# Five split weight pairs ahead in place of four, with 33 load slots in place of 35, in a fused decoder layer

### What is the reference?

```
def decoder_layer(x, pool_hist, conv_hist, start, attend, lp):
    h = rmsnorm(x, lp['g_mix_pre'])
    proj = h @ lp['w_in']                       # 2048 -> 4096: u, q, k, v
    ...
    pooled = pool_mix(u, pool_hist, start, lp['w_pool'], lp['pool_scale'])
    attn = attend(q, k, v)...                   # causal / paged block-sparse, 8 heads
    mix = jnp.concatenate([pooled, attn], axis=-1) @ lp['w_out']
    x = x + rmsnorm(mix, lp['g_mix_post'])
    f, new_conv = conv_ffn(rmsnorm(x, lp['g_ffn_pre']), conv_hist, lp['w_gate'], lp['w_up'],
                           lp['conv_w'], lp['conv_b'], lp['w_down'])
    x = x + rmsnorm(f, lp['g_ffn_post'])

def conv_ffn(h, conv_hist, w_gate, w_up, conv_w, conv_b, w_down):   # D_FF = 5632
    gt = h @ w_gate
    ext = jnp.concatenate([conv_hist.astype(gt.dtype), gt], axis=1)
    c = conv_b
    for j in range(CONV_W):
        c = c + ext[:, j:j + L] * conv_w[j]
    f = jax.nn.gelu(c, approximate=True) * (h @ w_up)
    return f @ w_down, ext[:, L:]
```

### What was edited?

From pair WIDE (the start of the third feed-forward stage) on, the ring of split halves has five places in place of four, so the splits run five pairs ahead of TensorE. The fifth high half takes the place of the load slot `q_slot`, the fifth low half that of the load slot over the table constants (`tables`), so 33 load slots are left. The plan of slots (`lo_at`) is told of the earlier splits. At pair WIDE - 1 two pairs are split at once.

```diff
--- before.py
+++ after.py
@@ -91,6 +91,9 @@
 P_FFN = P_MIX + KT * NN // 2
 PAIRS = P_FFN + NCH * (KT + CT * NN // 2)
 
+WIDE = P_FFN + KT
+assert WIDE % RING == 0
+
 
 H_OWN = 7
 
@@ -196,7 +199,9 @@
         home = [v_slots, page, v_slots, page, page, None, page, None]
 
         gpre_sb = sb("gpre_sb", [P, 2 * KT])
+        c_base = nc.sbuf_base
         cst = sb("cst", [P, C_ALL])
+        fifth_lo = at("fifth_lo", [P, 2 * NB], c_base, C_ROPE + 2, F32R)
         ident = cst[:, C_IDENT:C_IDENT + P]
         pscale = cst[:, C_PSCALE:C_PSCALE + NH]
         valid = cst[0:ROWS, C_VALID:C_VALID + 1]
@@ -220,7 +225,7 @@
         rope_a = sb("rope_a", [P, HEADS_PER, 32])
         rope_b = sb("rope_b", [P, HEADS_PER, 32])
         sb("q_rest", [P, CT * ROWS + 2 * NB - (nc.sbuf_base - q_base) // 4])
-        q_slot = at("q_slot", [P, 2 * NB], q_base, CT * ROWS)
+        fifth_hi = at("fifth_hi", [P, 2 * NB], q_base, CT * ROWS, F32R)
         p_base = nc.sbuf_base
         pT_dec = sb("pT_dec", [P, PAGES, HC])
         u_sb = at("u_sb", [ROWS, NB], p_base, 0)
@@ -245,8 +250,6 @@
         w_slots |= {("a", i): a_reg[:, 4096 + i * 2 * NB:4096 + (i + 1) * 2 * NB] for i in range(4)}
         w_slots |= {("kT", i): a_reg[:, i * 2 * NB:(i + 1) * 2 * NB] for i in range(4)}
         w_slots |= {("v", i): v_slots[:, i] for i in range(QUAD)}
-        w_slots["q", 0] = q_slot[:, :]
-        w_slots["tables", 0] = cst[:, C_ROPE:C_ROPE + 2 * NB]
         raw_in = {slot: sem("raw_in_%s%d" % slot) for slot in w_slots}
         xT_first = sem("xT_first")
         xT_loaded = [sem(f"xT_loaded{i}") for i in range(8)]
@@ -421,7 +424,22 @@
 
         def lo_at(s):
 
-            return s - RING + 1.5
+            return s - RING + (1.5 if s <= WIDE + RING else 0.5)
+
+        def halves(s):
+
+            j = s % RING if s < WIDE else (s - WIDE) % (RING + 1)
+            return (w_hi[:, j], w_lo[:, j]) if j < RING else (fifth_hi[:, :], fifth_lo[:, :])
+
+        def used_before(s):
+
+            return s - RING if s < WIDE + RING else s - RING - 1
+
+        def splits_at(s):
+
+            if s + RING < WIDE + RING - 1:
+                return (s + RING,)
+            return (s + RING, s + RING + 1) if s == WIDE - 1 else (s + RING + 1,)
 
         def group_at(s):
 
@@ -439,8 +457,6 @@
         joins |= {("a", 0): AT[5, 6] + 1, ("a", 3): AT[5, 4] + 1.2, ("a", 1): P_MIX + 1, ("a", 2): P_MIX + 1}
         joins |= {("kT", i): P_MIX + 2 * (NH - 3) + 2 for i in range(4)}
         joins |= {("v", i): P_MIX + 2 * NH + 2.5 for i in range(4)}
-        joins["q", 0] = P_MIX + 2 * (NH - 3) + 2
-        joins["tables", 0] = P_MIX + 2 * (NH - 3) + 3
         free_at, loads, slot_of = dict(joins), {slot: [] for slot in w_slots}, []
         for s in range(PAIRS):
             usable = [slot for slot in w_slots if s < PAIRS - len(w_slots) or slot[0] != "a"]
@@ -483,10 +499,8 @@
                 elif group == "a":
                     sp.wait_ge(*complete["oT_dec"])
                     sp.wait_ge(vn_stored, 16)
-                elif group in ("kT", "q"):
+                elif group == "kT":
                     sp.wait_ge(*complete[("s", NH - 1)])
-                elif group == "tables":
-                    sp.wait_ge(masked, NH)
                 elif group == "v":
                     sp.wait_ge(*complete[("o", NH - 1)])
                     sp.wait_ge(v_stored, 16)
@@ -530,7 +544,8 @@
             def weights(s):
 
                 pe.wait_ge(lo_ready, s + 1)
-                return [(w_hi[:, s % RING, e * NB:(e + 1) * NB], w_lo[:, s % RING, e * NB:(e + 1) * NB]) for e in range(2)]
+                hi, lo = halves(s)
+                return [(hi[:, e * NB:(e + 1) * NB], lo[:, e * NB:(e + 1) * NB]) for e in range(2)]
 
             def product(out, hi, lo, w, first, last):
                 pe.matmul(out, hi, w[0], start=first, stop=False)
@@ -846,8 +861,8 @@
                 arrived, turn_no, slot = raw_slot(s)
                 act.wait_ge(arrived, 16 * (turn_no + 1))
                 if s >= RING:
-                    act.wait_ge(pair_used, s - RING + 1)
-                act.activation(w_hi[:, s % RING], slot, ACT.Copy).then_inc(hi_ready, 1)
+                    act.wait_ge(pair_used, used_before(s) + 1)
+                act.activation(halves(s)[0], slot, ACT.Copy).then_inc(hi_ready, 1)
 
 
             act.dma_start(gpre_sb[:, :], gpre).then_inc(gpre_in, 16)
@@ -1084,7 +1099,8 @@
                         act.activation(root[:, :], var[:, :], ACT.Sqrt)
                     if (i == 7 and stage == "gate" and c > 0) or (stage, c, i) == ("up", 0, 1):
                         evict_gate(c)
-                    split_hi(s + RING)
+                    for ahead in splits_at(s):
+                        split_hi(ahead)
                     s += 1
                     if (stage, c) == ("gate", 0) and i + 3 < KT // 2:
                         split_rows_hi(i + 3)
@@ -1114,7 +1130,8 @@
                 if s >= PAIRS:
                     return
                 dve.wait_ge(hi_ready, s + 1)
-                dve.tensor_tensor(w_lo[:, s % RING], raw(s), w_hi[:, s % RING].bitcast(F32), ALU.subtract).then_inc(lo_ready, 1)
+                hi, lo = halves(s)
+                dve.tensor_tensor(lo, raw(s), hi.bitcast(F32), ALU.subtract).then_inc(lo_ready, 1)
 
             dve.memset(ones[:, :], 1.0)
             dve.memset(q_blk[:, :], 0.0)
@@ -1431,7 +1448,8 @@
                         add_residual(i + 4)
                     if (stage, c) == ("gate", 0) and i + 3 < KT // 2:
                         split_rows_lo(dve, i + 3)
-                    split_lo(s + RING)
+                    for ahead in splits_at(s):
+                        split_lo(ahead)
                     s += 1
                     up = activated_at(stage, c)
                     if up is not None and i == 3:
```

### Where does the old version spend its time?

One profiled execution on the slowest core, in us unless ns is written; L12 is line 12 of the kernel. 1 busy time (PEld: TensorE's weight loads), 2 busy tenths in 40 slices (PEclk: granted clock), 3 DMA queues, 4 the chain that ended last, 5 costly groups with the idle time before them and its releaser, 6 DMA issues.

```text
span 753.3 us, 9998 instructions; the slowest of 8 cores (747.1 to 753.3 us)
## 1 busy us (share of the span) xinstructions
PE 719.4 (96%) x3572; PEld 466.3 (62%) x3572; DVE 554.1 (74%) x592; ACT 474.0 (63%) x605; POOL 173.8 (23%) x165
## 2 busy tenths in 40 slices
PE   5999999999999999997899999999999999999885
PEld 4677776877766766664455565656566565655453
DVE  4944159333572136878899999999999999999796
ACT  6912137433473135886777787787877787776664
POOL 0004218032114200000013505234150504223140
PEclk9999999999999998998999999999999999999998
DMA  8951629499667999899999999999999999999991
GB/s 261 311 204 56 224 87 294 143 307 339 229 200 249 331 338 316 280 293 340 333 330 335 326 333 333 326 334 329 331 329 330 329 326 337 325 330 334 323 322 43
DMA packets 59432, 215.43 MB, mean 286 GB/s; under 512 B 7085, under 2 KB 7085, under 8 KB 59046
## 3 DMA queue, kind: packets, MB, share of 16 engines
q1 hardware_dynamic: 53848, 194.49, 78.7%
q0 software_dynamic: 5392, 20.29, 8.4%
q10 hardware_dynamic: 144, 0.02, 0.0%
HBM read 213.43 MB, written 1.34 MB: 285 GB/s over the span
## 4 chain that ended last, share of the span: by engine, by line
PE 75%; DVE 9%; DMA 8%; ACT 3%; DVEq 2%; issue 2%; ACTq 0%; SPq 0%
PE ps L536 23%; PE ps L538 22%; PE ps L537 22%; DVE w_lo L1117 5%; DMA w_raw<-pairs 3%; DMA region_v<-pairs 2%; DMA cst<-pairs 2%; ACT w_hi L850 2%; PE ps L569 2%; PE ps L627 1%; PE ps L658 1%; PE ps L802 1%; PE ps L701 1%; DVE col L1264 1%; PE ps L695 1%
## 5 line engine op out<-in xcount | busy, mean ns | idle before, releaser
L1117 DVE TENSOR_TENSOR w_lo<-w_raw,w_hi 128x1024 fp32r<-128x1024 f32 x136 | 171.8, 1280 | 133.2 <-ACT w_hi L850 118.9
L850 ACT ACTIVATE w_hi<-w_raw 128x1024 fp32r<-128x1024 f32 x136 | 143.4, 1058 | 148.2 <-PE ps L538 133.9
L536 PE MATMUL ps<-w_hi,h_hi 128*70 128x512 f32 x352 | 140.6, 399 | 4.7 <-DVEq L420 2.3
L536 PE MATMUL ps<-w_hi,hT 128*128 128x512 f32 (+1 forms) x320 | 129.1, 403 | 10.7 <-DVE w_lo L1117 10.7
L538 PE MATMUL ps<-w_hi,h_lo 128*70 128x512 f32 x352 | 139.2, 396 | 0.0
L537 PE MATMUL ps<-w_lo,h_hi 128*70 128x512 f32 x352 | 139.1, 395 | 0.0
L538 PE MATMUL ps<-w_hi,hT 128*128 128x512 f32 (+1 forms) x320 | 126.7, 396 | 0.0
L537 PE MATMUL ps<-w_lo,hT 128*128 128x512 f32 (+1 forms) x320 | 126.4, 395 | 0.0
L1117 DVE TENSOR_TENSOR w_lo<-h_reg,w_hi 128x1024 fp32r<-128x1024 f32 x79 | 100.8, 1291 | 12.5 <-ACT w_hi L850 10.1
L850 ACT ACTIVATE w_hi<-h_reg 128x1024 fp32r<-128x1024 f32 x79 | 82.8, 1057 | 21.0 <-PE ps L538 14.9
L1117 DVE TENSOR_TENSOR w_lo<-region_a,w_hi 128x1024 fp32r<-128x1024 f32 x61 | 80.8, 1350 | 5.8 <-ACT w_hi L850 4.2
(11 more groups left out here) (209 smaller groups left out, 899.6 us busy)
## 6 DMA issues: line engine op xcount, KB each, us to landing
w_raw<-pairs SPq DMA_DIRECT2D x136, 512.0 KB
h_reg<-pairs SPq DMA_DIRECT2D x79, 512.0 KB, 18.8
region_a<-pairs SPq DMA_DIRECT2D x61, 512.0 KB, 18.8
region_k<-pairs SPq DMA_DIRECT2D x36, 512.0 KB, 18.3
region_v<-pairs SPq DMA_DIRECT2D x32, 512.0 KB, 18.8
q_slot<-pairs SPq DMA_DIRECT2D x8, 512.0 KB, 19.0
cst<-pairs SPq DMA_DIRECT2D x8, 512.0 KB, 18.2
region_a<-xT SPq DMA_DIRECT2D x7, 516.0 KB, 15.1
```

Source lines behind the costliest of these rows:

```text
L536: pe.matmul(out, hi, w[0], start=first, stop=False)
L850: act.activation(w_hi[:, s % RING], slot, ACT.Copy).then_inc(hi_ready, 1)
L1117: dve.tensor_tensor(w_lo[:, s % RING], raw(s), w_hi[:, s % RING].bitcast(F32), ALU.subtract).then_inc(lo_ready, 1)
```

### What were the times without the change?

| | us |
|---|---|
| Executions: median (lowest to highest) | 796.5 (755.1 to 806.66) |
| The profiled execution's own time / its span | 755.12 / 753.3 |
| Spans of the eight cores | 747.1 to 753.3 |
| PE / DVE / ACT busy over the span | 719.4 / 554.1 / 474.0 |
| DVE low halves from w_raw, mean of one | 1.280 |
| ACT high halves from w_raw, mean of one | 1.058 |
| PEld waiting for DVE w_lo, 330 to 750 us | 19.9 (44 times, longest 2.1) |
| Load of a pair into q_slot, issue to landing, median | 19.0 |

### What was expected?

The prediction took the weight loads, not the depth of the split, to set the end, with gain 0. It summed 755.1 + 1.5 (two slots fewer) + 1.6 (later f_lo) = 758.2 us, predicting 758 us, range 752 to 808 us.

### What happened to the run time?

Run time stayed within half a per cent, up by 0.31%.

| | us, or ratio |
|---|---|
| Changed kernel, median of 15 executions (lowest) | 757.88 (755.97) |
| Kernel before, median of 15 executions (lowest) | 769.5 (753.6) |
| Ratio of the times, 95% interval | 1.0031 [1.0018, 1.0043] |
| Spans of the eight cores, after | 753.1 to 756.1 |

The change costs 0.31%, some 2.3 us. The ratio leaves disturbed executions out, and several of those of the kernel before were disturbed; its two medians (796.5 of 3 and 769.5 of 15 executions) are therefore no base for the comparison, and its undisturbed executions lie at 753.6 to 755.4 us.

The account below looks back on a forecast made before the run.

Parts of the forecast that it names:

- the base of the forecast: Whole kernel: 758 us, built on 755.1 us; executions before lay between 755.1 and 806.66 us; chance of within 2% 0.90.
- the delayed f_lo: Start of the last down stage: f_lo stands behind the next pair, which lands one load later, costing 1.6 us.
- this delay in each of ten chunks: Feed-forward chunks: DMA holes, every in-order activation one starved load later, 1.6 us each, about 774 us; slower by over 2% 0.06.
- TensorE's last eight pairs then follow as before: Last down stage: after the later f_lo, TensorE's remaining eight pairs run as before, with no time added.
- the two missing slots: At 300 to 340 us: loads short of free slots, up to two pairs (3.2 us) fetched later, taken as 1.5 us.
- 20 us of TensorE's waits as what a fifth pair covers: From the third feed-forward stage: a fifth pair covers VectorE's and ScalarE's other turns, for which TensorE waits some 20 us.
- the loads set the end: From the third feed-forward stage: loads are slowest, 1.59 us per pair against TensorE's 1.4 and VectorE's 1.3.
- the stock: Feed-forward part: pairs loaded before the stage hide the slow supply and are used up late, in the last 110 us.
- a faster TensorE would only meet the empty stock sooner: Late feed-forward part: TensorE made faster by the fifth pair then waits for DMA instead; expected gain 0.

### Why the prediction came out as it did

**Main cause.** The change makes this kernel 2.3 us slower (1.0031 [1.0018, 1.0043]) because of where the last chunk's f_lo stands in VectorE's order (f_lo is the low half of the activated values, which the last down stage must have before its first matmul). ScalarE and VectorE run their splits one pair further ahead, and near the end the splits wait for landing loads, so the last chunk's GELU, product and f_lo behind them come one split, and its load, later. TensorE then waits 2.0 to 3.1 us for f_lo in place of 0.9 to 1.7, and on six of eight cores its clock was then at the lower level for a part of the last stage, which took 12.6 to 13.9 us there in place of 11.3. Moving only the last chunk's activation, product and split one place earlier, with the five pairs ahead and the 33 slots kept, gave 0.9992 [0.9980, 1.0004]. Moving them one place later in the kernel before gave 1.0031 [1.0019, 1.0044].

**Wrong: the base of the forecast.** The prediction added 3.1 us to the profiled execution's 755.1 us; the measured addition is 2.3 us and the median 757.88. But it set its 758 us beside a stated time before of 796.5 us, a median of three executions, against which it is a fall of 5%, while its text argued for a small rise and its chances for no change. As a forecast of the direction this step failed: on an equal base the change makes the kernel 0.31% slower. That 758 us lies near 757.88 is partly luck, as two of the terms behind it were wrong and cancelled (below).

**Right: the delayed f_lo.** It was said to come one load later, 1.6 us, and to start the last stage later. On the slowest cores it came 1.45 us later (734.63 against 733.18), while the split it had stood behind started at the same time in both (731.95 and 731.97). The prediction also feared this delay in each of ten chunks, which would have given 774 us; it cost time only in the last one, since in the body a chunk took 33.71 us in place of 33.85.

**Wrong: "TensorE's last eight pairs then follow as before".** This step put the length of the last stage at no change and left the clock out. On the slowest core the last stage took 12.9 us in place of 11.4, so 1.4 us more, with matmuls 0.43 us apart in place of 0.23 and a granted clock of 0.82 and 0.76 in the two stretches of 4 us. With eight filler matmuls in the wait, and f_lo as late as before them, the stage took 11.3 us on every core and the kernel 1.0012 [0.9998, 1.0027] times the kernel before. The Trainium skill, "TensorE: Matmul & The Clock Gate", in the section "Wait — 56ns, not 53.3ns?", gives 426.7 ns from start to start of matmuls of 512 columns at the lower clock and 215.7 ns at the upper. The trace agrees for the lower one, 0.43 us; at the upper one these matmuls stand 0.23 us apart, and the measurement decides.

**Wrong: the two missing slots, priced at 1.5 us.** With 33 slots and four pairs ahead the kernel took 0.9991 [0.9978, 1.0003] of the time before. A DMA share under 1.00 between 300 and 340 us was read as a shortage that two fewer slots would deepen. With the whole change it was 0.92 to 0.98 there over the eight cores, as before, and 1.00 from 340 to 640 us: no hole opened. This term was too large by about as much as the missing clock term (1.5 and 1.4 us), so the sum came out near by luck.

**Wrong: 20 us of TensorE's waits as what a fifth pair covers.** The prediction held that the loads set the end, that loads landed ahead (the stock) hide this until late, and that a faster TensorE would only meet the empty stock sooner. The traces bear that out: at full rate a load comes every 1.59 us, from 400 us on ScalarE first waits for one at about 675 us on the slowest cores, and up to 685 us TensorE set the pace itself, 33.85 us per chunk of 24 pairs, 1.41 per pair. With an eighth of the feed-forward loads left out the kernel took 749.88 us in place of 755.18, and with five pairs ahead 748.63. But the 20 us in the table were waits of TensorE's weight loads (PEld), most of which ran beside the previous matmuls. In the 240 us from 400 us on the kernel before has 7.3 us of them and the changed kernel 2.2, while the matmuls themselves waited 1.6 and 1.7 us for low halves:

```profile
PEld ps L536 <- DVE w_lo L1117: 7.3, 22, 2.1
```
```profile
PEld ps L551 <- DVE w_lo L1134: 2.2, 1, 2.2
```

So TensorE gained only 0.14 us per chunk, about 1 us over the seven chunks of this stretch. That the loads would take the gain back was right: at 723 us both kernels are level (723.0 and 722.9 in the median of the cores).

**What stays open.** The wait for the last gate transposes grew too (1.13 us at 709 us before, 3.42 us at 711 us after on the slowest cores), since the gate eviction stands behind a split that waits. It was not tried alone. Inside the changed kernel the cores that waited 2.3 to 3.0 us there have their next transposes at 722.5 to 722.8 us, and the one that did not wait at 722.9, so no cost shows; but the slowest core, which waited longest, had them at 725.5, and that the wait had no part in this is not shown. What share of the loss is clock and what share is the later f_lo is known only roughly: 1.4 and 1.45 us on the slowest cores of two profiles, and about 0.2% and 0.1% by the times, whose intervals are as wide as that. Why one core loses the clock after such a wait and another does not stays open as well.

### What carries over to other kernels?

Running further ahead moves everything that stands in program order behind the ahead-running work. Where that work waits for data, each small operation behind it comes later by one arrival, so when the depth of a pipeline changes, re-place the operations that the last stage waits for. Price a wait of a pipelined engine from the pace between two fixed points of its own work, not from the sum of the waits of its weight loads. And put a predicted time and the time it is compared with on the same base.

### What did the runs show of the hardware?

I had not expected that a wait of 2 to 3 us, with TensorE at work before and after it, can be followed by a stretch at the lower clock. It need not be: over all eight cores of all the kernels run here, the last stage (48 matmuls, 11.3 us at the upper clock) was stretched on nine cores, after waits of 2.11 to 3.14 us, and it was not on eight others, after waits of 2.02 to 2.43 us. No wait of up to 1.74 us before this stage was followed by it. Where it came it cost 1.3 to 1.6 us of the stage on eight of the nine cores and 2.6 us on one, as much as the late f_lo itself.

The lower clock is not special to the changed kernel, and it does not always cost time. Some 25 us earlier, where TensorE waits for the last gate transposes or for a low split, two cores of the kernel before show it as well, after waits of 2.00 and 3.74 us (granted clock 0.74 from 711 to 715 us on the latter), and six cores of the changed kernel, after waits of 2.0 to 3.4 us. Yet both kernels are level at 723 us, where the loads set the pace. So the lower clock cost time here only in the last stage, where no wait for a load follows that could hide it; that reason is argued from these traces and was not tried alone.
